# Modulation-sum adds of a two-block kernel placed at other tiles

### Which function is being tuned?

```python
def reference(...):
    x = first_block(...)       # norm, w_in (1024 x 3600), mLSTM + Hyena mixing, w_out, MLP 1024 -> 4096 -> 1024
    return second_block(x, ...)

def second_block(x, c, w_ada, b_ada, ...):
    mod = jnp.einsum('bd,de->be', jax.nn.silu(c), w_ada[l]) + b_ada[l]
    sh1, sc1, g1, sh2, sc2, g2 = jnp.split(mod[:, None, :], N_MOD, axis=-1)
    h = rmsnorm(x, norm1_g[l]) * (1.0 + sc1) + sh1
    ...                        # projections, dilated attention, pooling, out projection
    x = x + g1 * mixed
    h2 = rmsnorm(x, norm2_g[l]) * (1.0 + sc2) + sh2
    x = x + g2 * peer_ffn(h2, ...)      # gathers expert rows by index
    return rmsnorm(x, final_g)
```

### Which lines change?

Only the list of places changes; the adds, their order, the four buffers and the rule that puts the loads into the queue stay.

```diff
-ADA_AFTER = ([-14, -13, -13, -12] + list(range(-7, 0)) + [n for n in range(32) if n % 9 % 2 == 0 or n in (1, 3, 7)]
-             + [n for n in range(32, 63) if n % 4 != 3 and n != 41] + list(range(64, 68)))
-ADA_AFTER += range(72, 72 + 2 * DC * RING - len(ADA_AFTER))
+ADA_AFTER = ([-14, *(n for n in range(-13, -8) for _ in range(2))] + list(range(-7, 0))
+             + [n for n in range(64) if n % 3 != 2] + [72, 73, 74])
+assert len(ADA_AFTER) == 2 * DC * RING
```

### What did one profiled run look like?

The page is one execution under the profiler, slowest core; times in us unless marked ns, Lnnn a source line. Parts: engine busy times, 40 slices in busy tenths (PEclk is TensorE's granted clock), DMA queues, the critical chain, the costliest instruction groups (busy, mean ns, idle before and its releaser), DMA issues.

```text
span 617.5 us, 9010 instructions; the slowest of 8 cores (596.1 to 617.5 us)
## 1 busy us (share of the span) xinstructions
PE 533.6 (86%) x3367; PEld 401.3 (65%) x3367; DVE 399.9 (65%) x760; ACT 284.5 (46%) x664; POOL 93.1 (15%) x113
## 2 busy tenths in 40 slices
PE   5999999999997888889988999888989768777774
PEld 4877676667577877788887988877756645222221
DVE  3878765458985878768875877666662188333333
ACT  4647235544554368779865544524343123111112
POOL 1000001101211112223210100201200023333310
PEclk9999999999899999999989999989989988555555
DMA  8984332152214989887978999990697959999994
GB/s 241 273 258 140 109 121 73 42 164 70 68 61 134 317 286 282 270 271 252 279 248 293 257 284 296 278 319 10 194 290 251 293 191 301 341 344 343 346 333 137
DMA packets 35931, 139.86 MB, mean 226 GB/s; under 512 B 4133, under 2 KB 4400, under 8 KB 31600
## 3 DMA queue, kind: packets, MB, share of 16 engines
q1 hardware_dynamic: 29952, 100.68, 51.7%
q0 software_dynamic: 5648, 38.26, 18.9%
q10 hardware_dynamic: 288, 0.36, 0.2%
HBM read 139.15 MB, written 0.13 MB: 226 GB/s over the span
## 4 chain that ended last, share of the span: by engine, by line
PE 44%; DMA 34%; DVE 15%; issue 2%; ACT 2%; SPq 1%; DVEq 0%; ACTq 0%
DMA ada_w<-in_w_ada 17%; DMA experts<-in_experts,expert_i 13%; PE psum L497 8%; PE psum L453 5%; PE psum L454 5%; PE psum L455 5%; DMA ring<-in_tiles 4%; PE psum L496 4%; DVE w_lo L1454 3%; PE psum L598 3%; DVE acc L1630 2%; PE psum L604 2%; PE psum L578 2%; DVE experts L1968 1%; PE psum L563 1%
## 5 line engine op out<-in xcount | busy, mean ns | idle before, releaser
L1454 DVE TENSOR_TENSOR w_lo<-ring,w_hi 128x512 fp32r<-128x512 f32 x144 | 99.9, 733 | 29.6 <-ACT w_hi L1084 28.6
L1084 ACT CAST w_hi<-ring 128x512 fp32r<-128x512 f32 x146 | 84.1, 619 | 20.1 <-PE psum L497 9.2
L1630 DVE SCALAR_TENSOR_TENSOR acc<-ada_w,silu_c,acc 128x768 f32<-128x768 f32 x56 | 58.4, 1044 | 48.7 <-DMA ada_w<-in_w_ada 48.5
L497 PE MATMUL psum<-h,w_hi 128*128 128x448 f32 x256 | 82.3, 378 | 7.9 <-DVE w_lo L1454 7.9
L497 PE MATMUL psum<-ff,w_hi 128*128 128x448 f32 x256 | 83.7, 381 | 2.4 <-DVE w_lo L1454 2.4
L453 PE MATMUL psum<-h,w_hi 128*128 128x256 f32 (+1 forms) x256 | 77.6, 303 | 6.6 <-DVE w_lo L1454 4.6
L1968 DVE CUSTOM_DVE_ANT_0 experts<-experts,psum 128x1024 f32<-128x1024 f32 x32 | 39.0, 1221 | 52.8 <-DMA experts<-in_experts,expert_i 51.9
L454 PE MATMUL psum<-h,w_hi 128*128 128x256 f32 (+1 forms) x256 | 72.4, 283 | 0.0
L496 PE MATMUL psum<-ff,w_lo 128*128 128x224 f32 x248 | 67.3, 271 | 5.9 <-DVE w_lo L1454 5.8
L455 PE MATMUL psum<-h,w_lo 128*128 128x256 f32 (+1 forms) x256 | 72.3, 283 | 0.0
L496 PE MATMUL psum<-h,w_lo 128*128 128x224 f32 x224 | 60.1, 268 | 0.1
(11 more groups left out here) (359 smaller groups left out, 919.8 us busy)
## 6 DMA issues: line engine op xcount, KB each, us to landing
ring<-in_tiles SPq DMA_DIRECT2D x86, 512.0 KB, 5.5
more_ring<-in_tiles SPq DMA_DIRECT2D x54, 512.0 KB, 6.0
ada_w<-in_w_ada SPq DMA_DIRECT2D x64, 384.0 KB, 6.8
const<-in_const POOLq DMA_DIRECT2D x1, 1504.0 KB, 10.8
mixT<-in_x SPq DMA_DIRECT2D x2, 512.0 KB, 8.0
const<-in_const POOLq DMA_DIRECT2D x2, 512.0 KB, 10.3
xT<-in_x_kept SPq DMA_DIRECT2D x1, 896.0 KB, 10.2
ks<-in_filt_w POOLq DMA_DIRECT2D x1, 512.0 KB, 9.4
```

The lines of the kernel that those rows point to most:

```text
L497: step = mm(banks[bank][:, 0:2 * KEPT], w[0], both, start=begin, stop=last and c == DC - 1)
L1084: nc.scalar.copy(w_hi[:, j % 2, half(n)], tile_of(j)[:, half(n)]).then_inc(tile_rounded, 1)
L1454: tt(w_lo[:, j % 2, half(n)], tile_of(j)[:, half(n)], w_hi[:, j % 2, half(n)], ALU.subtract).then_inc(rest_by_vector, 1)
L1630: stt(dst, ada_w[b][:, :], sc[:, i:i + 1], dst, ALU.mult, ALU.add).then_inc(ada_added, 1)
```

### What were the times without the change?

| | |
|---|---|
| time, median of 3 runs | 624.46 us (620.58, 624.46, 654.72) |
| span of the profiled execution, slowest core | 617.5 us |
| spans of the 8 cores | 596.1 to 617.5 us |
| TensorE busy | 533.6 us (86%) |
| VectorE busy | 399.9 us (65%) |
| ScalarE busy | 284.5 us (46%) |
| HBM read | 139.15 MB, 226 GB/s over the span |
| chain of waits, by engine | PE 44%, DMA 34%, DVE 15% |
| chain of waits, its largest lines | loads of `ada_w` 17%, loads of `experts` 13% |

### What happened to the run time?

New time over old: 1.0175, so slower.

The changed kernel took 636.4 us (median of 5 runs, 630.58 to 663.32), the kernel before 624.46 us (median of 5, 620.58 to 654.72). The ratio is 1.0175, with a 95% interval of 1.0096 to 1.0254: about 11 us slower. In some runs one half of the chip is disturbed, whatever the kernel; the ratio leaves those runs out, the medians do not.

The account below looks back on a forecast made before the run. The prediction saw the MLP between two limits, 2.64 us per tile with TensorE busy and 3.04 us with it partly idle. Mixing +5, MLP -4, kq tiles -2 and tail -2 made -3 us: 621 us, 611 to 631 in 8 of 10.

Parts of the forecast that it names:

- the adds mostly do not hide: +5 us: Mixing steps: seven more adds of 1.02 us, 7.1 us of VectorE in a busy stretch, would cost 5 us.
- The loads land in time: Mixing steps: with a DMA share of only 0.23, the added adds' loads would arrive before they are needed.
- MLP -4 us: MLP: 43 adds for 44, seven for nine beside the first ten tiles, would recover part of TensorE's slow stretches, 4 us.
- Kq tiles -2 us: Kq tiles: four adds fewer, 4.1 us of VectorE, half of it on the path, would save 2 us.
- Tail -2 us: Tail: the 8.33 us wait stays; two 384 KB loads fewer, 1.4 us each, not all on the path, save 2 us.
- strongest way to the other side, 632 us: Mixing adds wholly in the chain, two per step also waiting for loads, and no MLP gain: 632 us.

### Why was the prediction wrong?

The prediction was 621 us, in a range of 611 to 631 us, from +5 us in the mixing, -4 us in the MLP, -2 us at the kq tiles and -2 us in the tail. Measured were 636.4 us, and a ratio of 1.0175.

**Main cause: the seven adds put into mixing steps 24 to 27 cost about 7 us of VectorE time there, and TensorE's clock, which falls in the wait that they make, costs about 3 us more.** From the first add to the MLP the kernel lost 10.5 us by the medians of the eight cores, out of 12.4 in all. Seven VectorE operations of the same shape in the same places, with no load and no other change, gave the same delay: the MLP started at 230.2 us, against 230.3 in the changed kernel and 219.3 before. With the seven adds taken out of the mixing again and put late in the stream, as before, and only the MLP's new spacing kept, the ratio to the kernel before was 1.0040 (0.9988 to 1.0092).

**The step that failed first: "the adds mostly do not hide: +5 us" in the mixing; it was +10.5 us.** The place was right and the size was half. Two things were missing from the 5 us.

- *VectorE, 7 us in place of 5.* On core 0 VectorE was busy 27.77 of 30 us there, and I read the remaining 2.2 us as room. But VectorE sets the pace in these steps. Core 0 has two waits of VectorE for TensorE in them (0.92 and 0.43 us); core 2 shows none, so nothing could hide there. The adds took 9.9 us and not 7.1, since three of their four places run beside GpSimd, where an add took 1.5 to 2.0 us. Three operations that had stood beside GpSimd before got 2.7 us faster (on core 2 2.36, 1.95 and 1.41 us before, 1.28, 1.28 and 0.42 us after), so about 7.2 us were left.
- *TensorE's clock, 3 us, which was in no term of the sum.* TensorE idled 4.7 us for VectorE, and its granted clock from 180 to 190 us was 0.51 to 0.67 on all cores (1.00 before). With 20 small matmuls put into that wait the clock was 1.00, the first group of products behind it began 0.8 us sooner and the second 3.0 us sooner; 7.0 us of the delay stayed. The Trainium skill says in "TensorE: Matmul & The Clock Gate", section "What's actually happening", that throttled is the default state and activity releases the throttle; that run agrees (0.66 without the small matmuls, 1.00 with them, on the same core).

Another 1.0 us came up to the MLP; no run takes it by itself.

**"The loads land in time" was right.** No add of the mixing waited for its piece.

**The second step that failed: MLP -4 us; it was +0.6 us.** The prediction took most of the adds' waits for pieces to hide behind tiles already rounded, and expected that fewer pieces beside the first ten tiles would bring back part of the stretches in which TensorE idles. Neither held. The waits mostly do not hide: with the load of each MLP add one tile earlier in the queue, and nothing else changed, they fell from 34.7 to 10.6 us on core 0, and its MLP took 168.4 us in place of 188.1 (by the medians of the cores 170.0 in place of 187.4). And neither the number of pieces nor their bytes paces those tiles: it is when each load is issued. It stands behind a tile's fetch that waits for a slot, and it lands about 7 us later, when VectorE is already waiting and the next tile's rest stands behind the add. Two tiles in three still had an add (the prediction says every third tile), and in the MLP of core 0 the adds waited 34.7 us in 27 waits, against 32.5 us in 25 before, so the spacing could not help.

**Kq tiles -2 us: -2.1 us up to the second out projection, as forecast. Tail -2 us: it was +2.9 us.** The gain at the kq tiles is not sure: that part took 67.1 us before and 65.0 us after, but 65.8 and 69.7 us in two other kernels that keep four adds there. For the tail, the prediction took 12.85 us in the chain of waits for time that a peer tile is waited for. It is the time from that load's issue to its landing: TensorE idled 0.37 us just before it was used, and 5.9 us over all the peer tiles on that core. The other piece of the chain, 8.33 us for an add's load, held 6.55 us of idle VectorE, and such a wait stayed, as expected. From the second out projection to the last VectorE instruction the three kernels with three adds left behind the kq tiles took 136.1 to 137.1 us, and the three with five adds there and four at the kq tiles 134.0 to 135.0 us (medians of the cores). That points to these places, but the cores of one profile lie further apart (132.3 to 140.9 us before), and no run changes this part by itself, so why the tail lost stays open.

**The prediction's strongest way to the other side, 632 us, named most of it:** the adds wholly in the chain of the mixing steps, and an MLP that gives nothing back. It put the rest on waits for loads, and there were none in the mixing; in their place were GpSimd and the clock.

### What carries over to other kernels?

Where one engine is almost always busy (VectorE here 27.77 of 30 us) and another waits for it, price extra work at its full length, and at the length that it has beside its neighbours there; and look at several cores before reading a gap as room. Price the idle time that it makes too: here TensorE waited 4.7 us and came back at a granted clock of 0.51 to 0.67. A load's stretch in the chain of waits is not the idle time of the engine that used it: 12.85 us of a load were 0.37 us of idle TensorE here. When adds wait for loads, look first at when each load is issued and behind what it stands, before the work is spread differently: here one tile earlier was worth 17 us in the MLP, and even spacing brought no gain.

### What was not expected of the hardware?

The adds and GpSimd's sums slow each other: 2.02 us for an add beside GpSimd and 0.97 us alone, and GpSimd's own pair of rests 3.43 us in place of 2.49. And the DMA had more to give in the MLP than its share of 0.90 to 0.94 busy suggested: 272 to 276 GB/s there, 287 to 312 GB/s with the loads issued a tile earlier, at a share of 0.96 to 0.99.
